# Moving the operands of split f32 matmuls inside SBUF: activations to a multiple of 256 bytes, split weights 64 bytes past one

## The chip, the cores and the metric

The kernel runs on one core of one Trainium2 chip. The metric is the time of one execution on the device in microseconds, as the median of several runs; lower is better. An engine profile of one execution of the kernel before is at hand. Addresses below are bytes within one partition of SBUF, the on-chip memory of 128 partitions from which TensorE reads both operands of a matmul.

## The reference, cut to what matters

The program is three transformer-like layers for 256 tokens of width 1024, all in float32. The first has an attention, a recurrence and a sparse expert layer that gathers rows of two large tables; the second and third each have a mixer and a gated feed-forward layer of width 2816. What matters here are the dense products of the second and third layer:

```python
def swiglu(h, w_gate, w_up, w_down):
    return (jax.nn.silu(h @ w_gate) * (h @ w_up)) @ w_down

def even_layer(x, c, ...):
    h = modulate(rms_norm(x, mix_norm), sh_m, sc_m)
    u = h @ w_in
    ...
    y = jnp.concatenate([y_a, y_b], axis=-1) @ w_out
    x = x + g_m[:, None, :] * y
    hf = modulate(rms_norm(x, ffn_norm), sh_f, sc_f)
    return x + g_f[:, None, :] * swiglu(hf, ffn_w_gate, ffn_w_up, ffn_w_down)

def odd_layer(x, c, ...):
    h = modulate(rms_norm(x, mix_norm), sh_m, sc_m)
    qkv = (h @ w_qkv).reshape(bsz, seq, 3, SB_HEADS, HEAD_DIM)
    ...
    x = x + g_m[:, None, :] * (o @ w_out)
    ...
```

## The kernel before

Activations are kept feature-major: a tensor of [128 partitions, 8 blocks, 256 tokens], so that one matmul holds a block of 128 by 128 weights in the array (the stationary operand) and streams one block of 128 by 256 activations (the streamed operand). The work is cut into units. A unit of a projection makes 256 output features and needs 16 blocks of weights; a feed-forward unit j makes 128 gate and 128 up features (`gate_up`, 16 blocks), and its down part (`down`, 8 blocks) adds the products of the 128 hidden features to all 1024 outputs. `both(j, ...)` runs `gate_up` of unit j and then `down` of unit j - 1, in a loop over the 22 units.

From the first input projection of the second layer on, each product is split: the weights are written as a high part in a reduced format (type fp32r, by ScalarE, `split`, line 756, into `whi`) plus a low part, the rest (by VectorE, line 1269, into `wlo`), and the activations likewise. Three matmuls then take the place of one, in the order of `THREE = ((0, 0), (0, 1), (1, 0))`: high weights by high activations, high weights by low activations, low weights by high activations. I call these a triple. The line of the matmul tells which unit it is:

- L2530 is `gate_up`: it streams `xh` and `yl`, with stationary `whi` and `wlo`.
- L2545 is `down`: it streams `fh` and `fl`, with stationary `dhi` and `dlo`.
- L2113 is `split_features`, the projections: it streams `xh` and `xl`, or `yh` and `yl`. L2498 and L2653 are the first units of the two output projections, with `yh` and `yl`.
- L2146 is `split_rows`, the value part of the query/key/value projection, turned round: it streams `whi` and `wlo` (two blocks of 128 columns) and holds blocks of `xh` and `xl`.
- L2574 and L2575 sum squares over heads: 512 columns of `yh`, then of `yl`, with a stationary block inside `yh`.
- L2076 is `plain_features`, the first unit of each feed-forward layer and of the query/key/value projection, unsplit and 257 columns wide: it streams `plain_xl` or `plain_yh`, which are other names for the memory of `xl` and `yh`.
- L2664 holds and streams blocks of `xh` as filler work between the attention pairs.

The profile leaves buffer numbers out: `whi` stands for `whi0` and `whi1`. In a name like `psum<-yl,whi` the streamed operand comes first for L2530, L2545, L2113 and L2498; in L2146, `whi,xl` streams `whi`. The profile also calls an fp32r operand of a matmul f32.

The order of TensorE's work is written out by hand, with counting semaphores; VectorE and ScalarE split the weights of the units ahead into two sets of buffers, and SyncE's queue loads the weights into `ring`. Layer weights come from HBM once. Tensors are placed one behind the other in the order in which they are declared, each size rounded up to 32 bytes. From the declared sizes the places before and after are:

| tensor | bytes | start before | past a multiple of 256 | start after | past a multiple of 256 |
|---|---|---|---|---|---|
| `xh` | 8192 | 86784 | 0 | 86784 | 0 |
| `fh0`, `fl0`, `fh1`, `fl1` | 1024 each | 145152 | 0 | 145152 | 0 |
| `yh` (`plain_yh`) | 8224, after 8448 | 149248 | 0 | 149248 | 0 |
| `yl` | 8192 | 157472 | 32 | 157696 | 0 |
| `dhi0`, `dlo0`, `dhi1`, `dlo1` | 4096 each | 165664 | 32 | 165952 | 64 |
| `xl` (`plain_xl`) | 8224, after 8448 | 182048 | 32 | 182528 | 0 |
| `whi0`, `wlo0`, `whi1`, `wlo1` | 8192 each | 190272 | 64 | 191040 | 64 |

Within a tensor a block of weights is 512 bytes per partition and a block of 256 activations 1024, so that every block has its tensor's remainder by 256.

Of the kernel before, what the change touches and what calls it, by code (L numbers as in the profile page):

```python
# [23 lines left out]
P = 128  # L24
D = 1024
T = 256
KT = D // P
# [124 lines left out]
def build(nc, xT, cols_d, w_d, alibi_d, masks_d, ident_d, tri_d, blk_d, sbmask_d, iota_d, subk_d, rg_d,  # L152
          u_d, v_d, out):
    with ExitStack() as ctx:
        def sb(name, shape, dt=F32):
            return ctx.enter_context(nc.sbuf_tensor(name, shape, dt))
# [117 lines left out]
        second = sb("second", [P, 12544])  # L274


        plain_x = {}
        for n, shape in [(f"{n}{i}", [P, 256]) for i in (0, 1) for n in ("fh", "fl")] + \
                        [("yh", [P, KT * (T + 1)]), ("yl", [P, KT, T])] + \
                        [(f"{n}{i}", [P, 1024]) for i in (0, 1) for n in ("dhi", "dlo")] + \  # L280
                        [("xl", [P, KT * (T + 1)])] + \
                        [(f"{n}{i}", [P, 2048]) for i in (0, 1) for n in ("whi", "wlo")]:
            if n in ("xl", "yh"):
                with nc.sbuf_tensor("plain_" + n, shape, F32) as plain:
                    plain_x[n] = plain[:, :].rearrange("p (k t) -> p k t", t=T + 1)
            tensor = sb(n, shape)
            S[n] = tensor[:, :, :] if len(shape) == 3 else tensor[:, :]
        for n in ("xl", "yh"):
            S[n] = S[n][:, 0:KT * T].rearrange("p (k t) -> p k t", t=T)
        xl = S["xl"]  # L290
# [179 lines left out]
        PLAIN = {UNIT0["ffn0"]: (3, "xl"), UNIT0["qkv"]: (4, "yh"), UNIT0["ffn1"]: (5, "xl")}  # L470
# [2303 lines left out]
```

## Time and profile before

| what | value |
|---|---|
| runs | 1462.07, 1463.32, 1464.83 us |
| median | 1463.32 us |
| span of the profiled execution | 1462.8 us (its own time is not listed apart) |
| TensorE busy, matmuls | 1345.0 us, 92% of the span, 7640 |
| VectorE busy | 993.6 us, 68% |
| ScalarE busy | 504.0 us, 34% |
| GpSimd busy | 573.9 us, 39% |
| transfers | 454.15 MB, 310 GB/s over the span |

The profile lists for every instruction its start and duration. Matmuls are pipelined, so one's duration reaches into the next one's, and the end is modelled; the pace is the distance from one start to the next. The chain of waits merges neighbouring instructions of one line into one piece with a count, and a piece that follows another without a gap ends where the next one starts, so that a long piece divided by its count gives the pace.

### The profile page before, as it was taken

How to read it: one execution, taken by the hardware profiler on the slowest of the kernel's cores; microseconds unless marked ns; L12 is line 12 of the kernel's file. 1: busy time of each engine (PE TensorE's matmuls, PEld its weight loads, DVE VectorE, ACT ScalarE, POOL GpSimd, SP SyncE). 2: the span in 40 equal slices, each digit the busy share in tenths (PEclk: the TensorE clock that was granted, in tenths of full speed). 3: DMA queues.
4: the chain of work that ended last, by engine and by line, in shares of the span. 5: the costliest groups of instructions: out<-in, count | busy, mean ns of one | idle time of the engine just before them, and what ended most of it. 6: DMA issues, size and time to landing. Idle time of an engine off the chain costs nothing.

```text
span 1462.8 us, 20294 instructions
## 1 busy us (share of the span) xinstructions
PE 1345.0 (92%) x7640; PEld 1018.6 (70%) x7640; DVE 993.6 (68%) x1771; ACT 504.0 (34%) x876; POOL 573.9 (39%) x620
## 2 busy tenths in 40 slices
PE   9999999998887788777888899999999999999998
PEld 8888985544442223222332499999999997999998
DVE  5998889958485676948454477778877456554544
ACT  2222223131112113311111275544435676644442
POOL 2420277777777777777777201122220000000000
PEclk9999999999999999999999999999999999999999
DMA  9967999999999999999999757598883442355440
GB/s 384 356 226 279 378 415 418 418 419 416 419 419 421 419 419 420 420 420 419 419 420 420 293 204 284 193 337 321 323 298 123 175 149 83 124 210 184 172 172 29
DMA packets 114220, 454.15 MB, mean 310 GB/s; under 512 B 12064, under 2 KB 29616, under 8 KB 101088
## 3 DMA queue, kind: packets, MB, share of 16 engines
q0 software_dynamic: 81616, 297.84, 50.6%
q1 hardware_dynamic: 32528, 155.31, 28.6%
q8 instruction: 45, 0.74, 0.2%
q14 instruction: 31, 0.25, 0.0%
HBM read 452.06 MB, written 1.05 MB: 310 GB/s over the span
## 4 chain that ended last, share of the span: by engine, by line
PE 55%; DMA 16%; POOL 14%; issue 6%; DVE 6%; ACT 2%; SPq 0%; DVEq 0%; POOLq 0%; ACTq 0%
PE psum L2530 15%; POOL arena L680 14%; DMA arena<-v_d,arena 10%; PE psum L2113 8%; PE psum L2545 8%; PE psum L2413 6%; DMA arena<-u_d,arena 4%; PE psum L2045 3%; PE psum L2253 2%; DMA arena<-w_ada 2%; PE psum L2061 2%; PE psum L2146 1%; DVE ring L1318 1%; PE psum L2350 1%; PE psum L2391 1%
## 5 line engine op out<-in xcount | busy, mean ns | idle before, releaser
L2413 PE MATMUL psum<-arena 128*128 128x512 f32 x888 | 434.3, 616 | 93.2 <-DMA arena<-v_d,arena 90.4
L1623 DVE CUSTOM_DVE_ANT_0 arena<-arena,psum 128x1024 f32<-128x1024 f32 x227 | 273.4, 1220 | 171.3 <-DMA arena<-u_d,arena 170.6
L2413 PEld LDWEIGHTS psum<-arena 128*128 128x128 f32 x888 | 153.8, 190 | 331.9 <-DMA arena<-v_d,arena 208.2
L680 POOL DMA_INDIRECT arena<-u_d,arena x227 | 216.1, 952 | 93.2 <-issue 62.3
L680 POOL DMA_INDIRECT arena<-v_d,arena x231 | 217.2, 940 | 70.5 <-issue 58.3
L1269 DVE TENSOR_TENSOR wlo<-ring,whi 128x2048 fp32r<-128x2048 f32 x68 | 155.8, 2292 | 80.7 <-ACT whi L756 80.4
L2530 PE MATMUL psum<-xh,whi 128*128 128x256 f32 x672 | 191.8, 285 | 0.5 <-DVE wlo L1269 0.5
L2530 PE MATMUL psum<-yl,whi 128*128 128x256 f32 x672 | 190.7, 284 | 0.0
L2530 PE MATMUL psum<-xh,wlo 128*128 128x256 f32 x672 | 187.5, 279 | 0.0
L937 ACT ACTIVATE arena<-ident,arena 128x128 f32<-128x128 f32 x247 | 83.8, 391 | 233.4 <-PE psum L2413 117.8
L756 ACT ACTIVATE whi<-ring 128x2048 fp32r<-128x2048 f32 x66 | 125.7, 1904 | 19.6 <-PE psum L2113 15.2
L2530 PEld LDWEIGHTS psum<-xh,wlo 128*128 128x128 f32 x672 | 127.7, 190 | 0.0
L2530 PEld LDWEIGHTS psum<-yl,whi 128*128 128x128 f32 x672 | 127.7, 190 | 0.1
L2530 PEld LDWEIGHTS psum<-xh,whi 128*128 128x128 f32 x672 | 126.3, 188 | 0.8 <-DVE wlo L1269 0.7
L695 POOL DMA_DIRECT2D second<-w_ada x64 | 46.3, 724 | 188.8 <-DVE second L1318 109.6
L2545 PE MATMUL psum<-fh,dhi 128*128 128x256 f32 x352 | 99.3, 282 | 2.8 <-DVE fl L1883 2.8
L2545 PE MATMUL psum<-fh,dlo 128*128 128x256 f32 x352 | 99.1, 282 | 0.0
L2545 PE MATMUL psum<-fl,dhi 128*128 128x256 f32 x352 | 99.0, 281 | 0.0
L1296 DVE TENSOR_TENSOR dlo<-ring,dhi 128x1024 fp32r<-128x1024 f32 x44 | 53.9, 1225 | 61.8 <-ACT dhi L787 61.8
L787 ACT ACTIVATE dhi<-ring 128x1024 fp32r<-128x1024 f32 x44 | 46.7, 1062 | 130.6 <-PE psum L2545 130.6
L2113 PE MATMUL psum<-xh,whi 128*128 128x256 f32 x240 | 69.8, 291 | 0.0
L2545 PEld LDWEIGHTS psum<-fh,dhi 128*128 128x128 f32 x352 | 66.4, 189 | 3.5 <-issue 3.5
(348 smaller groups left out, 2405.6 us busy)
## 6 DMA issues: line engine op xcount, KB each, us to landing
ring<-w_ffn SPq DMA_DIRECT2D x44, 1536.0 KB, 6.8
second<-w_ada POOLq DMA_DIRECT2D x64, 384.0 KB, 6.6
arena<-w_ada SPq DMA_DIRECT2D x50, 384.0 KB, 8.1
ring<-w_inproj SPq DMA_DIRECT2D x14, 1024.0 KB, 9.6
ring<-w_qkv SPq DMA_DIRECT2D x12, 1024.0 KB, 4.8
ring<-w_l0in SPq DMA_DIRECT2D x10, 1024.0 KB, 6.4
arena<-w_peerq SPq DMA_DIRECT2D x7, 1024.0 KB, 9.8
sq<-w_ada SPq DMA_DIRECT2D x14, 384.0 KB, 8.2
```

Of the source, the lines that this page charges most:

```text
L680: g.indirect_dma_start(row_buffer(kind, n), None, u_d if kind == "u" else v_d, bass.IndirectOffsetOnAxis(S["idx"][:, n // SLOTS, n % SLOTS ...
L695: g.dma_start(ada2_slot[i % ADA2_RING].rearrange("p (u c) -> p u c", u=2), ada_weights(1, i)).then_inc(row_in[i % ADA2_RING], 16)
L756: a.activation(r32(S[f"whi{w_buffer(g)}"]), slot(g, 0, 2048), ACT.Copy).then_inc(w_hi, 1)
L787: a.activation(r32(S[f"dhi{j % 2}"]), slot(g, 2048, 3072), ACT.Copy).then_inc(d_hi, 1)
L937: a.activation(S["diag"][:, c % DIAGS, :], ident[:, :], ACT.Copy, scale=S["wts"][:, n // SLOTS, n % SLOTS:n % SLOTS + 1]).then_inc(diag_re ...
L1269: v.tensor_tensor(r32(S[f"wlo{w_buffer(g)}"]), slot(g, 0, 2048), S[f"whi{w_buffer(g)}"], ALU.subtract).then_inc(w_lo, 1)
L1296: v.tensor_tensor(r32(S[f"dlo{j % 2}"]), slot(g, 2048, 3072), S[f"dhi{j % 2}"], ALU.subtract).then_inc(d_lo, 1)
L1623: v.tensor_tensor_reduce(row, row, xrow[n // SLOTS], 1.0, 0.0, ALU.mult, ALU.add, S["act"][:, n // SLOTS, n % SLOTS:n % SLOTS + 1]).then_i ...
L2113: ins = t.matmul(bank[g % 2][:, b * T:(b + 1) * T], w(i, b, k), r32((hi, lo)[j][:, k, :]), start=(b == 0 and k == 0 and i + j == 0), stop= ...
L2413: ins = t.matmul(vacc[tt][:, at], S["diag"][:, c % DIAGS, :], row[:, at], start=(n % SLOTS == 0), stop=(n == LAST_PE[tt]))
L2530: ins = t.matmul(bank[g % 2][:, b * T:(b + 1) * T], r32(w[i][:, b, k, :]), r32((xh, S["yl"])[jj][:, k, :]), start=(b == 0 and k == 0 and i ...
L2545: ins = t.matmul(bank[2 + n // 2][:, 256 * (n % 2):256 * (n % 2) + 256], r32(w[i][:, n, :]), r32(S[f"{('fh', 'fl')[jj]}{u % 2}"]), start=( ...
```

## The change

The change pads the two activation buffers that are also used 257 columns wide from 2056 to 2112 elements, and puts three unused tensors of 16, 48 and 16 elements between the buffers. The plain views keep their shape. Nothing else is edited; the same instructions read and write the same tensors at other addresses. The whole diff is:

```diff
+        PLAIN = -(-KT * (T + 1) // 64) * 64
         plain_x = {}
         for n, shape in [(f"{n}{i}", [P, 256]) for i in (0, 1) for n in ("fh", "fl")] + \
-                        [("yh", [P, KT * (T + 1)]), ("yl", [P, KT, T])] + \
+                        [("yh", [P, PLAIN]), ("yl", [P, KT, T]), ("shift0", [P, 16])] + \
                         [(f"{n}{i}", [P, 1024]) for i in (0, 1) for n in ("dhi", "dlo")] + \
-                        [("xl", [P, KT * (T + 1)])] + \
+                        [("shift1", [P, 48]), ("xl", [P, PLAIN]), ("shift2", [P, 16])] + \
                         [(f"{n}{i}", [P, 2048]) for i in (0, 1) for n in ("whi", "wlo")]:
             if n in ("xl", "yh"):
                 with nc.sbuf_tensor("plain_" + n, shape, F32) as plain:
-                    plain_x[n] = plain[:, :].rearrange("p (k t) -> p k t", t=T + 1)
+                    plain_x[n] = plain[:, 0:KT * (T + 1)].rearrange("p (k t) -> p k t", t=T + 1)
```

## Rows read from the trace of the kernel before

**Rows 1.** The page's busy table: us, share of the span, instructions.

```profile
PE 1345.0 (92%) x7640; PEld 1018.6 (70%) x7640; DVE 993.6 (68%) x1771; ACT 504.0 (34%) x876; POOL 573.9 (39%) x620
```

**Rows 2.** Stretches: length, busy PE, PEld, DVE, ACT, POOL (count), clock, DMA, GB/s.

```profile
950.00:1100.00 150.00, 150.00 (x1267) 150.00 (x1267) 119.54 (x123) 62.06 (x70) 37.56 (x52) 1.00 0.88 318
1300.00:1440.00 140.00, 140.00 (x1182) 140.00 (x1181) 69.33 (x66) 58.16 (x66) 0.00 (x0) 1.00 0.44 159
```

**Rows 3.** Chain of waits, second feed-forward layer: start, length, engine, line, count.

```profile
1301.21 5.71 PE psum L2530 x48
1306.91 2.84 PE psum L2545 x24
1309.76 5.70 PE psum L2530 x48
...
1446.50 5.71 PE psum L2530 x48
```

**Rows 4.** Lines view, 1300 to 1440 us: group and count, busy us, mean ns.

```profile
L2530 PE MATMUL psum<-yl,whi 128*128 128x256 f32 x262 | 74.4, 284 | 0.0
L2530 PE MATMUL psum<-xh,whi 128*128 128x256 f32 x263 | 74.3, 282 | 0.0
L2530 PE MATMUL psum<-xh,wlo 128*128 128x256 f32 x262 | 73.1, 279 | 0.0
...
L1269 DVE TENSOR_TENSOR wlo<-ring,whi 128x2048 fp32r<-128x2048 f32 x17 | 39.0, 2292 | 23.4 <-ACT whi L756 23.4
L2545 PE MATMUL psum<-fh,dlo 128*128 128x256 f32 x132 | 37.2, 282 | 0.0
L2545 PE MATMUL psum<-fl,dhi 128*128 128x256 f32 x132 | 37.1, 281 | 0.0
L2545 PE MATMUL psum<-fh,dhi 128*128 128x256 f32 x131 | 36.9, 281 | 0.0
```

**Rows 5.** Tiles `whi`, `dhi`, whole span: count, duration min/median/max ns, first and last start.

```profile
L2530 PE MATMUL psum<-yl,whi x672: 276/284/285, 928.7 to 1451.8; 128*128 128x256 f32 x168
...
L2113 PE MATMUL psum<-xh,whi x240: 277/283/467, 844.9 to 1177.7; 128*128 128x256 f32 x120
...
L2113 PE MATMUL psum<-xl,whi x240: 278/284/285, 845.1 to 1177.8; 128*128 128x256 f32 x120
...
L2113 PE MATMUL psum<-yl,whi x96: 282/284/285, 901.2 to 1265.8; 128*128 128x256 f32 x96
...
L2146 PE MATMUL psum<-whi,xl x64: 276/280/283, 1178.6 to 1205.3; 128*128 128x256 f32 x64
...
L2498 PE MATMUL psum<-yl,whi x16: 283/284/285, 895.5 to 900.8; 128*128 128x256 f32 x16
...
L2653 PE MATMUL psum<-yl,whi x16: 281/283/285, 1228.6 to 1247.0; 128*128 128x256 f32 x16
...
L2545 PE MATMUL psum<-fl,dhi x352: 277/281/286, 935.1 to 1457.5; 128*128 128x256 f32 x176
```

**Rows 6.** Lines L2574 and L2575, 512 columns wide, same columns.

```profile
L2574 PE MATMUL psum<-yh x8: 395/396/396, 1136.9 to 1184.8; 128*128 128x512 f32 x8
...
L2575 PE MATMUL psum<-yl,yh x8: 394/399/401, 1137.1 to 1185.0; 128*128 128x512 f32 x8
```

**Rows 7.** Timeline, one row-form unit, first and last of 48: start, duration.

```profile
1185.24 0.29 PE L2146 MATMUL psum<-whi,xh 128*128 128x256 f32 x1
...
1190.78 0.28 PE L2146 MATMUL psum<-wlo,xh 128*128 128x256 f32 x1
```

**Rows 8.** Line L2076, plain matmuls of 257 columns: count, duration min/median/max ns.

```profile
L2076 PE MATMUL psum<-plain_xl,ring x64: 377/380/383, 919.9 to 1274.5; 128*128 128x257 f32 x64
L2076 PE MATMUL psum<-plain_yh,ring x32: 378/380/383, 1122.2 to 1129.0; 128*128 128x257 f32 x32
```

**Rows 9.** Tile `yl`, its writer on VectorE, same columns.

```profile
L1263 DVE SCALAR_TENSOR_TENSOR yl<-sq,mcol,xh x16: 476/480/486, 926.4 to 1278.0; 128x256 fp32r<-128x256 f32 x16
```

**Rows 10.** Line L2664, filler matmuls on `xh` alone, same columns.

```profile
L2664 PE MATMUL psum<-xh x16: 279/282/333, 1208.8 to 1213.9; 128*128 128x256 f32 x16
```

## The prediction

> **What bounds the kernel now.** I began with the page's busy table: TensorE is busy 92% of the span, and apart from its own weight loads no engine is above 68% [rows 1]. An average says little here, so I next cut the span into stretches. In the two feed-forward stretches (950 to 1100 us and 1300 to 1440 us) TensorE is busy for all of 150 and all of 140 us at a granted clock of 1.00 (the 2.4 GHz level); VectorE, second there, has 119.5 us of work in 150 [rows 2]. There the pace of one matmul after another is the time. The chain of waits says the same: it runs through gate-and-up units of 48 matmuls and down units of 24 with no wait between them [rows 3]. The gather stretch before 850 us runs on row transfers and plain f32 matmuls, which read none of the moved tensors but for the first splits of the input; it should not move.
>
> So the question is how far apart two split matmuls start. From the chain: the unit at 1301.21 us and the one at 1446.50 us are 17 periods apart, 145.29 / 17 = 8.546 us each; 2.84 us of that is the down unit, 5.706 us the gate-and-up unit [rows 3]. A gate-and-up unit is 16 triples (high activation by high weight, low by high, high by low), so a triple takes 356.7 ns, 118.9 per matmul. A down unit is 8 triples, 355.0 ns each, 118.3 per matmul. The durations in the lines view hold a constant tail beyond the spacing, but their differences can be used: in a triple of gate-and-up the high-by-high matmul takes 282 ns, the one that streams the low activations 284, the third 279; the three of down take 281, 281 and 282 [rows 4].
>
> **What the change does, part by part.** No instruction, wait, semaphore or transfer is added, removed or moved: it stays at 7640 matmuls. Only addresses change. Worked out from the declared sizes (the table in the section on the kernel), in bytes past a multiple of 256: `yl` goes from 32 to 0, `xl` and its plain twin from 32 to 0, the down weights from 32 to 64; the high activations stay at 0, the split gate-and-up weights at 64. The arithmetic of the padding is plain (8448 is 33 times 256, and 64 + 192 closes a 256 again), so I give "it does not place what it says" no chance of its own. Four effects have to be priced.
>
> 1. *The low activations as streamed operand, 32 to 0.* This is the term that matters. They are streamed in 672 matmuls of the feed-forward layers and 240 + 96 + 16 + 16 of the projections, 1040 in all [rows 5]. What is 32 bytes off costs, in the present trace, can be read three ways. (a) Against its own neighbours: 284 ns against the mean of 282 and 279, so 3.5 ns [rows 4]. (b) A pair of wide matmuls, 512 columns with the same stationary block, streams `yh` (at 0) in 396 ns and `yl` (at 32) in 399: 3 ns for twice the columns [rows 6]. (c) Whole triples: 356.7 in gate-and-up against 355.0 in down, where both activations are already at 0, so 1.7 ns; or against 353.6 in the row form of the query/key/value projection, which streams the weights (at 64, a multiple of 64 like 0) and holds the activations: 48 matmuls from 1185.24 to 1190.78 us, 5.54 / 47 = 117.9 ns each [rows 7]. That is 3.1 ns. The bounds are 0 and 3.5 ns; I take 3.5, since (a) compares the same shape, unit and weights, and (c)'s second reading gives nearly as much. 1040 x 3.5 = 3.6 us. By 1.7 it would be 1.8 us.
>
> 2. *The down weights as stationary operand, 32 to 64.* The nearest rows are those of (c): the row form, whose stationary blocks lie at 0 in two of three matmuls, has 353.6 ns per triple and down 355.0 with all three at 32. That is 1.4 ns per triple, 352 triples [rows 5], 0.5 us. The bounds are a loss of 1.7 (down becomes as gate-and-up is now: 0.6 us the other way) and a gain of 1.4; I take the gain, the smaller.
>
> 3. *`xl` as stationary operand and as plain operand.* The plain matmuls stream 257 columns from the plain twin of `xl` (at 32) in 380 ns and from that of `yh` (at 0) in 380 [rows 8]: nothing. As stationary block it stands in 64 matmuls [rows 5]; even at (a)'s 3.5 ns that is 0.2 us, at term 2's 0.5 ns per matmul below 0.1. Nothing.
>
> 4. *The writers.* VectorE writes `yl` in 480 ns and the split weights `wlo` (2048 columns at 64) in 2292 [rows 4, 9]. Per column, no row shows a dependence on the start. Even if one gained or lost some per cent, it hides behind TensorE: in the period of 8.546 us VectorE has 119.5 / 150 x 8.546 = 6.8 us of work [rows 2], so 1.7 us is free. If TensorE gets 1% faster, 0.09 us of this goes.
>
> What a matmul saves in the feed-forward stretches goes straight into the end, since nothing there waits for anything but TensorE. In the projections the units also run back to back, but for the 16 low matmuls of the first output unit of the second layer, which wait for the attention pairs; they are worth 0.06 us.
>
> The sum: 3.6 + 0.5 = 4.1 us. The profiled execution has a span of 1462.8 us; the median of the runs shown is 1463.32, 0.5 above it, which I keep as what lies around the span. 1463.3 - 4.1 = 1459.2 us, 0.28% faster.
>
> The SBUF rule that speaks against this: the Trainium skill ("SBUF — State Buffer", in "Door 1: The DMA port swizzle") has 16-byte lines, with a price for crossing into a new one. Each of 0, 32 and 64 is the start of such a line, so by that rule term 1 is 0 and the time stays. The 284 against 279 and 282 [rows 4] speaks for a wider grain, but by little, and the sameness of 380 and 380 [rows 8] speaks for the rule.
>
> **Rivals.**
>
> *N, nothing that can be told.* A matmul that starts late is followed by one that starts early, and only the sum counts: the third of the triple is the shortest of all, 279 against down's 281 [rows 4]. Then term 1 is worth 1.7 ns at most and term 2 nothing or a loss: -1.8 to +0.6 us, 1461.5 to 1463.9; I put it at 1462.5. For it speaks that down, with no activation off by 32, is only 0.5% faster per matmul than gate-and-up. Against it speak (b) and the row form. The Trainium skill ("TensorE: Matmul & The Clock Gate", "Step-by-step: what each phase is for") gives the streamed and the stationary operand read ports of their own, by which the distance between them should not count; that would be this case.
>
> *S, slower.* The mechanism: the early third is only paid back from the late second, and a matmul with activation at 0 and weights at 64 costs in steady state what the first of a triple shows. That first one has a median of 283 ns in the projections [rows 5]. All three at 283 make 849 against 845 per triple, and in down 849 against 844: 1040 x 4 + 352 x 5 = 5.9 us, 1469.2. It decides when that pairing, alone, runs above about 282 ns. For it: 16 filler matmuls in the attention with both operands at 0 have a median of 282, not less than gate-and-up's mean of 281.7 [rows 10]. Against it: the same pairing is also the third of the triple, at 279.
>
> *G, a larger gain.* The distance of 64 bytes is itself what a matmul wants, and the third (279 ns, neither neighbour of it at 32) shows the state that all will have: 845 - 837 = 8 ns per triple and 844 - 837 = 7 in down: 1040 x 8 + 352 x 7 = 10.8 us, 1452.5. Against it: the first of the triple has that distance too, and takes 282. The Trainium skill ("TensorE: Matmul & The Clock Gate", "Back-to-back issue gap") has 109 ns for 256 columns; if the placement closed all of the 118.9 to that, an estimate by that page is some 40 us. No row of a split matmul comes near it.
>
> **How the numbers follow.** My forecast (a gain of 2.3 to 6 us, 1457.3 to 1461.0): 0.42. N: 0.36. S: 0.14. G: 0.08. The bound of what can be told from no change is 0.2%, 2.9 us: below 1460.4 is faster, above 1466.2 slower. Of the forecast's 0.42 about 0.02 lie inside the bound, so faster is 0.40 + 0.08 = 0.48, same 0.36 + 0.02 = 0.38, slower 0.14. The range of 8 in 10 runs from 1454.0 (it leaves out most of G) to 1466.5 (it holds N with both its ends and leaves out S).
>
> **What would show it.** Step 1 is right if, in the gate-and-up units, the low matmul drops from 284 to about 280 ns and the triple from 356.7 to 353 ns, so that the unit takes 5.65 us in the chain instead of 5.71. It is wrong if the low matmul drops and its neighbours rise by as much (N), or if all three stand at 282 or more (S). Step 2 is right if the down unit takes 2.83 us instead of 2.84; G would have it at 2.78. Step 3 is right if the plain matmuls stay at 380 ns, step 4 if the writers keep 480 and 2292 ns and VectorE stays clear of the chain in the feed-forward stretches. Everything before 840 us should stay as it is; if it moves by more than some tenths of a us, the difference between runs is not due to these addresses. What would break the forecast altogether is a dependence on something coarser than 256 bytes, since the weights also move by 768 bytes as a whole; no row here can show that.

## The result and the profile after

| | before | after |
|---|---|---|
| runs | 1462.07, 1463.18, 1463.32, 1464.83 us | 1450.0, 1453.17, 1455.23, 1456.08 us |
| median | 1463.25 us | 1454.2 us |
| ratio, 95% interval | | 0.993 [0.9917, 0.9943] |
| span of the profiled execution | 1462.8 us | 1448.2 us (its own time: 1450.0) |

The change makes the kernel faster by 9.05 us; 4.1 had been forecast. The profiled execution of after is the fastest of its four, so its profile shows a gain of 14.6 us in the span, more than the median. Its four runs lie 6 us apart, those of before 2.8.

The edit shifts the line numbers by one: L2531 is now `gate_up`, L2546 `down`, L2114 the projections. First the busy table and the same two stretches as in [rows 1, 2]:

```profile
PE 1329.8 (92%) x7640; PEld 1002.3 (69%) x7640; DVE 991.9 (68%) x1771; ACT 504.3 (35%) x876; POOL 575.1 (40%) x620
...
950.00:1100.00 150.00, 149.59 (x1286) 148.59 (x1285) 121.49 (x122) 60.85 (x69) 38.20 (x53) 1.00 0.88 319
1300.00:1440.00 140.00, 140.00 (x1238) 140.00 (x1237) 72.09 (x70) 59.48 (x69) 0.00 (x0) 1.00 0.42 151
```

The matmuls are as many, the clock is the same 1.00, and TensorE is as busy as before. But in the same 140 us of the second feed-forward layer 1238 matmuls fit instead of 1182: 4.7% more, where 1% had been forecast. The first layer's stretch gained 1.5%, 1286 against 1267. The chain of waits of after shows the pace itself; it answers to [rows 3]:

```profile
1293.61 5.44 PE psum L2531 x48
1299.05 2.72 PE psum L2546 x24
1301.77 5.44 PE psum L2531 x48
...
1432.33 5.44 PE psum L2531 x48
```

A gate-and-up unit takes 5.44 us, 5.44 / 48 = 113.3 ns per matmul, where it was 118.9; a down unit 2.72 us, also 113.3, where it was 118.3. From 1293.61 to 1432.33 us there are 17 periods of 8.16 us, one like the other. The lines view of 1300 to 1440 us answers to [rows 4]:

```profile
L2531 PE MATMUL psum<-xh,whi 128*128 128x256 f32 x272 | 75.1, 276 | 0.0
L2531 PE MATMUL psum<-yl,whi 128*128 128x256 f32 x272 | 75.1, 276 | 0.0
L2531 PE MATMUL psum<-xh,wlo 128*128 128x256 f32 x272 | 75.1, 276 | 0.0
...
L1270 DVE TENSOR_TENSOR wlo<-ring,whi 128x2048 fp32r<-128x2048 f32 x17 | 39.0, 2293 | 23.5 <-ACT whi L757 23.5
L2546 PE MATMUL psum<-fh,dlo 128*128 128x256 f32 x141 | 38.9, 276 | 0.0
L2546 PE MATMUL psum<-fh,dhi 128*128 128x256 f32 x141 | 38.9, 276 | 0.0
L2546 PE MATMUL psum<-fl,dhi 128*128 128x256 f32 x140 | 38.6, 276 | 0.0
```

All six matmuls stand at 276 ns, below the shortest mean that before had (279). The differences of 284, 282 and 279 within a triple are gone, and so is the difference between the two kinds of unit. But this holds for the second feed-forward layer. The projections of the second layer, earlier in the same execution, show another pace, in the chain and in the tiles:

```profile
842.50 14.14 PE psum L2114 x120
...
860.09 31.09 PE psum L2114 x264
...
L2114 PE MATMUL psum<-xl,whi x240: 276/281/283, 842.5 to 1171.7; 128*128 128x256 f32 x120
```

120 matmuls in 14.14 us and 264 in 31.09 make 117.8 ns. That is the forecast: a triple of 353.4 ns, and a low matmul of 281 where 284 was [rows 5]. So there are two paces after the change, 113.3 and 117.8 ns, where before had one per kind of unit, 118.9 and 118.3. In the first feed-forward layer of this execution both occur, a little over half of its triples at the quick one.

Where the 14.4 us lie that the last `yl` matmul of gate-and-up came earlier (1451.8 us in [rows 5], 1437.4 after): 2.6 us are there already at the first projection (844.9 and 842.3 us), 0.6 come in the projections and the first norm, 2.9 from the start of the first feed-forward layer to the last projection of query, key and value, and 8.3 from there on, nearly all in the second feed-forward layer.

### The profile page after: what moved, and what is told of

It reads as the page before. It is cut to its first block, busy times and chain, and to the rows that moved or that the text cites. A ratio compares the mean times of both kernels' runs of the same rounds, so it can differ in the third digit from the quotient of the medians.

```text
span 1448.2 us, 20294 instructions
## 1 busy us (share of the span) xinstructions
PE 1329.8 (92%) x7640; PEld 1002.3 (69%) x7640; DVE 991.9 (68%) x1771; ACT 504.3 (35%) x876; POOL 575.1 (40%) x620
## 4 chain that ended last, share of the span: by engine, by line
PE 54%; POOL 15%; DMA 15%; issue 7%; DVE 6%; ACT 2%; SPq 0%; DVEq 0%; ACTq 0%
POOL arena L681 15%; PE psum L2531 14%; PE psum L2114 8%; DMA arena<-v_d,arena 7%; PE psum L2546 7%; PE psum L2414 6%; DMA arena<-u_d,arena 6%; PE psum L2046 3%; DMA arena<-w_ada 2%; PE psum L2254 2%; PE psum L2062 2%; DVE wlo L1270 1%; PE psum L2147 1%; PE psum L2351 1%; PE psum L2174 1%
## 5 line engine op out<-in xcount | busy, mean ns | idle before, releaser
L2531 PE MATMUL psum<-xh,whi 128*128 128x256 f32 x672 | 189.2, 281 | 0.9 <-DVE wlo L1270 0.5
L2531 PE MATMUL psum<-xh,wlo 128*128 128x256 f32 x672 | 186.4, 277 | 0.0
L2531 PE MATMUL psum<-yl,whi 128*128 128x256 f32 x672 | 186.4, 277 | 0.0
L2531 PEld LDWEIGHTS psum<-xh,whi 128*128 128x128 f32 x672 | 126.6, 188 | 2.2 <-DVE wlo L1270 1.8
L2531 PEld LDWEIGHTS psum<-xh,wlo 128*128 128x128 f32 x672 | 126.4, 188 | 0.0
L2531 PEld LDWEIGHTS psum<-yl,whi 128*128 128x128 f32 x672 | 126.3, 188 | 0.1
L2546 PE MATMUL psum<-fh,dhi 128*128 128x256 f32 x352 | 97.9, 278 | 3.5 <-DVE fl L1884 3.5
L2546 PE MATMUL psum<-fl,dhi 128*128 128x256 f32 x352 | 97.6, 277 | 0.0
L2546 PE MATMUL psum<-fh,dlo 128*128 128x256 f32 x352 | 97.6, 277 | 0.0
L2114 PE MATMUL psum<-xh,whi 128*128 128x256 f32 x240 | 69.5, 289 | 0.0
L2546 PEld LDWEIGHTS psum<-fh,dhi 128*128 128x128 f32 x352 | 66.2, 188 | 4.2 <-issue 4.2
```

The costliest lines, as they stand in the source:

```text
L2114: ins = t.matmul(bank[g % 2][:, b * T:(b + 1) * T], w(i, b, k), r32((hi, lo)[j][:, k, :]), start=(b == 0 and k == 0 and i + j == 0), stop= ...
L2531: ins = t.matmul(bank[g % 2][:, b * T:(b + 1) * T], r32(w[i][:, b, k, :]), r32((xh, S["yl"])[jj][:, k, :]), start=(b == 0 and k == 0 and i ...
L2546: ins = t.matmul(bank[2 + n // 2][:, 256 * (n % 2):256 * (n % 2) + 256], r32(w[i][:, n, :]), r32(S[f"{('fh', 'fl')[jj]}{u % 2}"]), start=( ...
```

## The experiments

Each timed experiment stands against runs of the kernel before on the same chip. Where a unit's pace is given, it is the piece of the chain divided by its count. In the short diffs a line without a sign is from the changed kernel.

**1. The operands by themselves.** A kernel made for measuring runs bursts of 48 split matmuls in triples with activations and weights at every pair of remainders in steps of 32 bytes, each burst after a pause:

```python
for i in range(48): ins = t.matmul(at(i), W(i, 64), A(i, 0, 0), start=(i == 0), stop=(i == 47))
```

`W(i, b)` is a block of split weights at a remainder of b bytes, `A(i, a, b)` a block of high activations at a or of low ones at b.

> A kernel that leaves out the whole computation: it copies x to the output and runs bursts of 48 split matmuls (128 columns of weights held, 256 columns streamed, triples as in a unit), each burst after a short pause, with the activations at 0 to 224 and the weights at 0 to 224 bytes past a multiple of 256 in steps of 32, all 64 pairs, and eight more pairs with high activations at 0 and low ones at 32; three bursts each. Theory grid: the quick pace (113.3 ns from start to start) shows wherever both operands lie on multiples of 64, 16 of 64 pairs, and never elsewhere, where it is 117.8 to 119. Theory distance: the quick pace shows where weights and activations are 64 apart, whatever the activations' own place, that is in 8 of 64 pairs, and equal places are the worst (119.5). Theory of the prediction (a line more to fetch for an activation off 64, no second pace): 117.8 where both are multiples of 64, 118.3 with weights off, 118.9 or more with activations off, 113 nowhere.

Rows of its timeline: start, length, line, count. A burst's length is about 0.19 us for the first matmul, 46 paces, and 0.28 us for the last one's duration.

```profile
45.17 5.98 PE L236 MATMUL psum<-act_t,wt_t 128*128 128x256 f32 x48 [0.47 <-ACT pad L207]
57.96 5.89 PE L242 MATMUL psum<-act_t,wt_t 128*128 128x256 f32 x48 [0.46 <-ACT pad L207]
...
159.94 5.98 PE L290 MATMUL psum<-act_t,wt_t 128*128 128x256 f32 x48 [0.46 <-ACT pad L207]
172.77 5.89 PE L296 MATMUL psum<-act_t,wt_t 128*128 128x256 f32 x48 [0.47 <-ACT pad L207]
...
351.32 5.70 PE L380 MATMUL psum<-act_t,wt_t 128*128 128x256 f32 x48 [0.47 <-ACT pad L207]
```

L236 has both operands at 0, L290 both at 64: 5.98 us, 120 ns per matmul, in both. L242 has activations at 0 and weights at 64, L296 64 and 128: 5.89 us, 117.8. L380 has 192 and 0, again a distance of 64, and takes 5.70: 113.8 in the mean, 113.3 once it has settled. Over all 64 pairs it is the distance (weights less activations, by 256) that orders the paces; where each operand lies changes the pace only at 64, 96, 192 and 224, between two values:

| distance in bytes | 0 | 32 | 64 | 96 | 128 | 160 | 192 | 224 |
|---|---|---|---|---|---|---|---|---|
| ns per matmul | 119.7 to 119.9 | 118.2 | 117.8, at one place 113.8 | 118.7 to 118.8, at two places 117.3 | 118.6 to 118.8 | 119.8 to 120.0 | 117.8 or 113.3 | 116.7 or 117.8 |

These are means from the second to the last start of a burst; after some ten matmuls a burst at distance 0 stands at 120.0 and the quick one at distance 64 at 113.3. With high activations at 0, low ones at 32 and weights at 64, as before has in gate-and-up, the burst ran at 119.0 ns; the kernel's own unit had 118.9. The theory of the grid falls with L290, and the prediction's with the 113.3 ns. The theory of the distance has the order, but not all: of its 8 pairs at 64 one had the quick pace, and 160, which it did not name, is no better than 0.

**2. The activations alone.** The down weights stay at 32:

```diff
-                        [("yh", [P, PLAIN]), ("yl", [P, KT, T]), ("shift0", [P, 16])] + \
+                        [("yh", [P, PLAIN]), ("yl", [P, KT, T]), ("shift0", [P, 8])] + \
...
-                        [("shift1", [P, 48]), ("xl", [P, PLAIN]), ("shift2", [P, 16])] + \
+                        [("shift1", [P, 56]), ("xl", [P, PLAIN]), ("shift2", [P, 16])] + \
```

> The low activations moved as in the change (yl and xl at 0), the down weights left at 32, the gate-and-up weights at 64. Theory grid or distance, with the pace of each unit by its own operands: gate-and-up units can run at 113.3 or 117.8, down units stay at 118.3, and a unit's pace is chosen anew after each down unit; 1456 to 1460 us. Theory that one pace is carried over from unit to unit and broken by a unit off the grid: gate-and-up units at 117.8, none at 113.3; 1460 us. The prediction's step 1 (3.6 us from the low activations): 1459.6 us.

It takes 1455.09 us (1452.55 to 1457.69), ratio 0.9935 [0.9914, 0.9955]: nearly the whole gain. The chain of its second feed-forward layer:

```profile
1303.38 2.84 PE psum L2546 x24
1306.22 5.44 PE psum L2531 x48
```

Gate-and-up has the quick pace, 113.3; down keeps 118.3, unit by unit between the quick ones. So the quick pace need not be carried over from unit to unit: it comes back behind the slower down units. The theory of a carried pace falls, and the prediction's step 1 alone, priced at 3.6 us, gave 8.8.

**3. The down weights alone.** They go to 64, `yl` and `xl` stay at 32:

```diff
-                        [("yh", [P, PLAIN]), ("yl", [P, KT, T]), ("shift0", [P, 16])] + \
+                        [("yh", [P, PLAIN]), ("shifty", [P, 8]), ("yl", [P, KT, T]), ("shift0", [P, 8])] + \
...
-                        [("shift1", [P, 48]), ("xl", [P, PLAIN]), ("shift2", [P, 16])] + \
+                        [("shift1", [P, 56]), ("xl", [P, PLAIN]), ("shift2", [P, 8])] + \
```

> The down weights moved as in the change (to 64), the low activations left at 32. Pace by a unit's own operands: down units at 113.3 or 117.8, gate-and-up units unchanged at 118.9; 1458 to 1462.5 us. Pace carried over: down at 117.8, 1462.5 us. The prediction's step 2: 1462.8 us.

It takes 1462.87 us (1461.43 to 1464.62), ratio 0.999 [0.9981, 1.0]. In the chain gate-and-up has 5.71 us as before and down 2.83, 117.9 ns. Here down shows the slow pace, which is the size that term 2 of the forecast had (0.5 us); the time itself, 1.0 us less, can't be told from no change. In the second feed-forward layer of after the same units ran at 113.3.

**4. All split weights at the same remainder as the activations.** The three shifts are left out:

```diff
-                        [("yh", [P, PLAIN]), ("yl", [P, KT, T]), ("shift0", [P, 16])] + \
+                        [("yh", [P, PLAIN]), ("yl", [P, KT, T])] + \
...
-                        [("shift1", [P, 48]), ("xl", [P, PLAIN]), ("shift2", [P, 16])] + \
+                        [("xl", [P, PLAIN])] + \
```

> As the change, but all split weights at 0 past a multiple of 256 instead of 64, so that activations and weights have the same remainder. Theory grid: as the change, units at 113.3 or 117.8, 1450 to 1456 us. Theory distance: no unit at 113.3, 118 to 119.5 everywhere (the filler matmuls with both operands at 0 stood at 118 to 120), 1460 to 1466 us.

It takes 1467.92 us (1466.16 to 1471.47), ratio 1.0027 [1.0017, 1.0038]: slower than before, with every operand on a multiple of 256. Its chain:

```profile
1302.66 5.76 PE psum L2531 x48
1308.42 2.88 PE psum L2546 x24
```

That is 120.0 ns in both kinds of unit, as in the burst at distance 0, and more than the theory of the distance had said (119.5 at most, 1466 us at most); the theory of the grid falls. What helps is not that each operand lies on an even place but where the two lie to each other.

**5. Finer distances, and what stands before the burst.** Activations at 0, weights from 0 to 248 in steps of 8; each burst after a pause, right behind 12 split matmuls with weights at 32, or right behind 4 plain f32 matmuls:

```python
open_(n)
for i in range(4): t.matmul(pre(), raw[:, 128 * i:128 * i + 128], hT[:, i, :], start=(i == 0), stop=(i == 3))
for i in range(48): ins = t.matmul(at(i), W(i, 64), A(i, 0, 0), start=(i == 0), stop=(i == 47))
```

> A kernel that leaves out the whole computation and runs bursts of 48 split matmuls as the first such kernel did, activations at 0, weights at 0 to 248 past a multiple of 256 in steps of 8, each burst begun in three ways: after a pause, directly behind 12 split matmuls with weights at 32, and directly behind 4 plain f32 matmuls; twice each. Theory that the distance sets which paces exist and the beginning of a burst picks one: 113.3 ns shows near distances of 64 and 192 and in some beginnings only, 117.8 in the others; 120 at distance 0 whatever the beginning. Rival, the distance alone sets the pace: one pace for each distance in all three beginnings, and 64 gives 117.8 in all (then the 113.3 of the changed kernel comes from something else in it).

The three bursts with weights at 64 (after a pause, behind split matmuls, behind plain ones):

```profile
95.54 5.70 PE L264 MATMUL psum<-act_t,wt_t 128*128 128x256 f32 x48 [0.47 <-ACT pad L207]
...
311.92 5.62 PE L369 MATMUL psum<-act_t,wt_t 128*128 128x256 f32 x48
...
564.17 6.00 PE L497 MATMUL psum<-act_t,wt_t 128*128 128x256 f32 x48
```

The first matmul of a burst takes 0.19, 0.12 and 0.31 us here before the next one starts; after some matmuls the spacing settles at 113.3, 113.3 and 117.8 ns. So one distance can have two paces, and a burst keeps the one that it settles on in its first matmuls. The rival, one pace for each distance, falls. The kind of beginning alone does not say which pace it will be: in experiment 1 the same distance and places (L242), after a pause of 0.46 us where it is 0.47 here, settled near 117.8 in all three repetitions, and here at 113.3 in both. At 192 two repetitions of one burst differ as well: 113.3 and 117.8 after a pause, and again behind plain matmuls. A distance of 8 gave 115.6 after all three beginnings, 88 gave 113.3 or 116.7, and 232 gave the slowest, 123.2 behind split matmuls against 117.6 otherwise.

**6 and 7. The weights at 192 and at 224.** Only the lengths of the shifts change, here for 192:

```diff
-                        [("yh", [P, PLAIN]), ("yl", [P, KT, T]), ("shift0", [P, 16])] + \
+                        [("yh", [P, PLAIN]), ("yl", [P, KT, T]), ("shift0", [P, 48])] + \
...
-                        [("shift1", [P, 48]), ("xl", [P, PLAIN]), ("shift2", [P, 16])] + \
+                        [("shift1", [P, 16]), ("xl", [P, PLAIN]), ("shift2", [P, 48])] + \
```

> As the change, with all split weights at 192 past a multiple of 256, that is 64 before an activation's place instead of 64 past it. If what counts is 64 to either side: units at 113.3 or 117.8, 1450 to 1457 us. If only 64 past gives the quick pace: all units at 117.7 to 117.8, 1459 us.

> As the change, with all split weights at 224 past a multiple of 256. In the table of bursts that distance held 116.65 ns in five of eight places of the activations and every time it was repeated. If the bursts carry over: all units at 116.6 to 116.7, that is 2.2 ns less than before in 3120 matmuls and 1.7 in 1056, 8.7 us: 1455 us, and less spread between runs than the change (6 us). If a second pace exists there too, units below 116.

With 192 it takes 1459.36 us (1458.38 to 1460.54), ratio 0.9971 [0.9962, 0.9981]; nine in ten triples of its units run at 117.8 ns, the rest at 113.3. So 64 before an activation's place gives the quick pace too, but seldom, and the time is the 1459 of the other theory. A kernel that has the slow pace nearly everywhere thus takes what had been forecast for the change, 1459.2. With 224 it takes 1457.74 us (1456.21 to 1458.83), ratio 0.9958 [0.9942, 0.9975]; the units of the second feed-forward layer take 5.60 us, 116.7 ns, as the burst had. But that pace was not the only one: about half of the first feed-forward layer ran at 120.0 ns, and most of the projections ahead of it at 117.8, so that the 1455 us expected were missed.

**8 and 9. The weights at 8 and at 88.** The split weights become slices of two larger tensors, which allows any offset, here 8 bytes:

```diff
+                        [("yh", [P, PLAIN]), ("yl", [P, KT, T]), ("dsplit", [P, 4 * 1024 + 64]),
+                         ("xl", [P, PLAIN]), ("wsplit", [P, 4 * 2048 + 64])]:
...
+        for i, n in enumerate(("dhi0", "dlo0", "dhi1", "dlo1")):
+            S[n] = S["dsplit"][:, 2 + 1024 * i:2 + 1024 * i + 1024]
+        for i, n in enumerate(("whi0", "wlo0", "whi1", "wlo1")):
+            S[n] = S["wsplit"][:, 2 + 2048 * i:2 + 2048 * i + 2048]
```

> The change as it is, but the split weights of both kinds lie 8 bytes past a multiple of 256 instead of 64; nothing is left out of the computation. In the burst of 48 matmuls by itself a distance of 8 bytes gave 115.5 ns per matmul after every beginning, while 64 gave 113.3 or 117.8. Theory of the two paces (the distance decides which paces there are, the beginning of a unit picks one): there is only one pace here, so every unit should run at 115.5 ns: 3.4 ns less than before for some 3100 matmuls of gate-and-up and the projections, 2.9 less for 1056 of down, 13.6 us in all, 1449.6 us, with hardly any spread between runs; gate-and-up units of 5.54 us. Rival (the weights must start on a line of 16 or 32 bytes, and the burst was an accident of its own tensors): no better than the change, 1454 us or more, units of 5.65 us or longer.

> The change, with the split weights of both kinds 88 bytes past a multiple of 256 instead of 64; nothing is left out of the computation. In the burst by itself 88 gave 113.3 ns after a pause and behind split matmuls, 116.7 behind plain ones. Theory of the two paces: each unit at 113.3 or at 116.7 ns, so between 4100 x 2.2 = 9.0 us less than before (1454.3) and 4100 x 5.6 = 23 us less (1440.3); the likeliest is a mixture near 1447, and the spread between runs stays some 5 us. Rival (what counts is a start on a multiple of 64 bytes, with the quick pace there alone): no unit at 113.3, all at 116.7 or slower, 1454.3 us or more.

With 8 it takes 1454.51 us (1453.29 to 1456.08), ratio 0.9938 [0.9921, 0.9955]. The pace came out as expected, the time did not: 8.9 us less, not 13.6. The units (the edit moves the lines by two more):

```profile
1300.91 2.77 PE psum L2548 x24
1303.69 5.55 PE psum L2533 x48
```

2.77 / 24 = 115.4 and 5.55 / 48 = 115.6 ns. Of the 4.7 us that are missing 1.0 lies in the value part of query, key and value, which streams the weights and holds the activations: it slowed from 117.8 to 123.2 ns, 192 x 5.4. Turning the operands round turns the distance round, to 248; but the bursts had 117.8 there, so this alone does not explain it. Some 2.6 lie in the first feed-forward layer: from its first to its last gate-and-up matmul it gained 2.3 us (183.2 to 180.8), where the pace would have given 5.0 (experiment 11 has the likely cause). I can't place the rest.

With 88 it takes 1451.7 us (1448.92 to 1456.9), ratio 0.9922 [0.9892, 0.9951]. Its second feed-forward layer ran at 113.3 but for its first unit, about half of the projections at 113.3, and half of the first feed-forward layer at a third pace that its bursts had not shown, 120.0. The expectation of two paces missed this one; its middle value of 1447 was 4.7 us too low. The rival by which the quick pace needs a multiple of 64 falls.

**10. Distances between those of 5.** The same kernel with 4, 12, 20 and so on to 252:

> A measurement by itself: bursts of 48 split matmuls, the activations at a multiple of 256 bytes, the weights 4, 12, 20 and so on to 252 bytes past one, each after a pause, behind 12 split matmuls and behind 4 plain ones; all of the reference's computation is left out, so its time is no time of the kernel. Theory of the two paces: most distances have more than one pace, at 113.3 at best and 120 at worst, and the beginning picks; distances that have a single pace at 115.5 or below lie next to 8 (4 and 12). Rival (the paces belong to lines of 16 bytes): 4 and 12 equal 0, so 120.0, and 68 and 76 equal 64.

The bursts with weights at 76, after a pause, behind split and behind plain matmuls:

```profile
101.89 5.68 PE L267 MATMUL psum<-act_t,wt_t 128*128 128x256 f32 x48 [0.45 <-ACT pad L207]
...
320.06 5.63 PE L373 MATMUL psum<-act_t,wt_t 128*128 128x256 f32 x48
...
572.97 5.82 PE L501 MATMUL psum<-act_t,wt_t 128*128 128x256 f32 x48
```

All three settle at 113.3 ns; the plain one's 5.82 us stands against 6.00 with weights at 64. 52 did the same; no other distance did in all three beginnings. Both parts of the rival fall: 4 gave 118.3 and 12 gave 116.5 to 117.2, not 120.0, and 68 gave 118.3 in all three. The expectation for the neighbours of 8 fell as well, and 120 was not the worst: 204 gave 113.3 after a pause, and 123.4 and 119.9 in the two repetitions behind split matmuls.

**11. The weights at 76.** As experiment 8, with 19 elements in place of 2.

> The change, with the split weights of both kinds 76 bytes past a multiple of 256 instead of 64; nothing is left out of the computation. In the bursts by themselves 76 gave 113.3 ns per matmul after all three beginnings, 64 only after some. Theory of the two paces, with a floor in the first feed-forward stage (its period went no lower than about 8.36 us in the change, on a chain that leaves TensorE for the splits of ScalarE and VectorE, while the second feed-forward stage reached 8.16): all units at 113.3; the matmuls would give 3120 x 5.6 + 1056 x 5.0 = 22.7 us, of which the floor takes back 22 x 0.2 = 4.4: 18.3 less than before, 1445 us, with a spread of less than 2 us between runs. Rival 1 (no floor): 22.7 less, 1440.6. Rival 2 (the kernel has more beginnings than the three of the burst, and some of them pick a slow pace here as well, as 88 bytes met 120.0 which its bursts never showed): a mixture, 1450 to 1455 us, spread 5 us.

It takes 1447.46 us (1446.69 to 1449.11), ratio 0.9893 [0.9877, 0.991]: 16.2 us less than before and 7.8 less than the change in experiment 12, whose runs were taken beside these, with a spread of 2.4 us. In its profile the gate-and-up, down and projection units all have a matmul every 113.3 ns, apart from pauses and the first few matmuls behind one:

```profile
1304.57 2.72 PE psum L2548 x24
1307.29 5.44 PE psum L2533 x48
```

Rival 2, a mixture, falls, and so does rival 1, as the time lies 6.9 us above it. The value part stands at 119.9 ns here against 117.8 in the change, 192 x 2.1 = 0.4 us of the 2.5 by which the expectation was too low.

The floor in the first feed-forward layer that this expectation speaks of is read from the chain of the change, at 1001 to 1021 us:

```profile
1001.51 2.73 PE psum L2546 x24
1004.27 1.07 ACT dhi L788
1005.50 1.00 issue
1006.51 1.01 DVE second L1319
1007.52 0.34 DVE second L1881
1008.21 1.92 ACT whi L757
1010.15 2.30 DVE wlo L1270
1012.49 5.72 PE psum L2531 x48
1018.22 2.73 PE psum L2546 x24
1020.98 1.07 ACT dhi L788
```

Before, the chain stayed on TensorE from 948 to 1105 us and had such splits only ahead of this and behind it. Here it leaves TensorE at the end of a down unit, whose weights' buffer ScalarE may then write again; it goes through the splits of ScalarE and VectorE, with a second piece of VectorE's work on `second` between them, and comes back to TensorE at the next gate-and-up unit but one. From 1004.27 to 1020.98 us are 16.71 us for two units, 8.36 each. At the slow pace TensorE itself needs 5.65 + 2.83 = 8.48, so the loop is hidden; at the quick pace it needs 8.16, and the loop is late by 0.2 us per unit. In the second feed-forward layer VectorE has 72 us of work in 140 instead of 121 in 150 (windows above), the loop is shorter, and the period is 8.16. With the weights at 76 all units of both layers have the same pace, and the difference stays: the first layer's periods are 8.27 to 8.43 us, the second's 8.16. That the loop sets this period is read from the chain; I did not shorten the loop itself to prove it.

**12. The change once more.**

> The change itself once more, as it is. Theory of the two paces: the units of this execution run at 113.3 or 117.8 ns and at nothing between, but the sections that run at the one or the other differ from the first profile of the change; median within 1450 to 1457 us, spread some 5 us. Rival (the pace belongs to the place in the program: second feed-forward stage quick, projections slow): the same sections at the same paces as in the first profile.

1455.23 us (1450.08 to 1458.94), ratio 0.9939 [0.992, 0.9958]. The chain of this execution, in the projections and both feed-forward layers:

```profile
843.03 13.62 PE psum L2114 x120
860.11 30.01 PE psum L2114 x264
...
991.36 2.83 PE psum L2546 x24
994.19 5.46 PE psum L2531 x48
...
1301.27 5.65 PE psum L2531 x48
1306.92 2.83 PE psum L2546 x24
```

It is the same program, and the sections have changed places: the projections at 113.5 and 113.7 ns, which were slow in the first profile, and the second feed-forward layer at 117.7 and 117.9, which was quick, for all of its 22 units. From that layer's first gate-and-up matmul to the last down unit this costs 6.6 us (181.76 against 175.17, from the starts). The rival, by which the pace belongs to the place in the program, falls. A difference of this size is enough for the spread of 6 us that the runs of the change have; that it makes all of that spread is not shown, as only two of these runs have a profile, and experiment 4, with one pace nearly throughout, has a spread of 5.3 us too.

This execution also shows how little it takes. At 994 us the pace goes from 117.8 to 113.3 without a pause in the chain: the first starts of the gate-and-up unit lie 122, 114, 124 and 118 ns apart, and from there on it is 113 to 114. At 1019 us it goes back in the same way, with one distance of 123 ns between starts and 118 from there on. Both fall on the first matmuls of a unit.

## Why the prediction was wrong

**The step that failed** is the sum's term 1, and with it term 2: "The bounds are 0 and 3.5 ns; I take 3.5" per low matmul, and 1.4 ns per triple in down. The bounds were read from differences between rows of before, as if the best that a triple could reach were already in that profile. A triple without the offset of 32 measured 353.4 ns at one pace, which is this forecast, and 340 ns (3 x 113.3) at another that before never shows. In the second case the terms are 16.7 ns per triple and 355.0 - 340 = 15.0 in down. Experiment 2, term 1 by itself, took 8.8 us off, not 3.6. By 4.1 us the forecast has the change at the slow pace throughout; experiment 6, which is nearly that, took 1459.36 us. Which share is quick differed between the two executions with a profile, and the median gained 9.05.

**What counts** was put at "32 bytes off" a grid, as a price of each operand alone. The runs show the distance between the two: at distance 0 everything lies on the grid and takes 120.0 ns (experiment 4). A dependence on something coarser than 256 bytes, which the prediction could not rule out, is not needed: the weights of experiments 4 and 6 lie within 320 bytes of those of the change, and the bursts keep both operands in the same two tensors. The prediction's reading (b), the wide pair, was no evidence of an offset's price: `yl` went to 0 and 398 against 396 ns remain. The rows answer to [rows 6], and then to the plain matmuls of [rows 8], the writer of [rows 9] and the filler of [rows 10], which keep their durations:

```profile
L2575 PE MATMUL psum<-yh x8: 393/396/396, 1131.3 to 1178.6; 128*128 128x512 f32 x8
...
L2576 PE MATMUL psum<-yl,yh x8: 397/398/398, 1131.6 to 1178.9; 128*128 128x512 f32 x8
...
L2077 PE MATMUL psum<-plain_xl,ring x64: 377/380/383, 916.7 to 1267.7; 128*128 128x257 f32 x64
...
L1264 DVE SCALAR_TENSOR_TENSOR yl<-sq,mcol,xh x16: 471/477/485, 923.2 to 1271.2; 128x256 fp32r<-128x256 f32 x16
...
L2665 PE MATMUL psum<-xh x16: 278/282/334, 1202.7 to 1207.7; 128*128 128x256 f32 x16
```

**Term 3** held: plain matmuls 380 ns before and after. **Term 4** held for the writers, 477 and 2293 ns where 480 and 2292 stood. That VectorE stays clear of the chain did not hold: at the quick pace it enters the chain in the first feed-forward layer. The reserve of 1.7 us per period was VectorE's idle time; the loop over two engines and two buffers had less, 8.546 - 8.36 = 0.19 us.

**N** fell: the triples did get shorter. **S** fell for this change, since with the pairing of 0 and 64 alone all three matmuls of a triple have 281 or 276 ns of duration and not 283; but its sign, filler matmuls of distance 0 that are no quicker, was a true one, as experiment 4's 1467.92 us shows. **G** came nearest in the mechanism, "the distance of 64 bytes is itself what a matmul wants", and in the time, 1452.5; I gave it 0.08. It had only part of it: 64 is not special, as 52 and 76 kept to the quick pace better. What I held against it, that the first of the triple has that distance too and takes 282 ns, was no evidence: inside a triple that repeats, one matmul's duration contains its neighbours' delay, and the three together keep one pace. G's size was not right either: it expected one state of 349 ns per triple, and there are two, 340 and 353. That their mixture comes out near its 1452.5 is luck.

**What should not move** did: the first projection starts 2.6 us earlier in the first profile of after. In the profiles of the timed experiments and of the two kernels it lies between 842.3 and 845.6 us, with 842.8 in the repetition of the change, so this lies within the scatter of the gather stretch from one execution to the next and is no part of the gain.

The two rules that the prediction weighed: by the 16-byte lines of the Trainium skill ("SBUF — State Buffer", "Door 1: The DMA port swizzle"), as the prediction applied them, one multiple of 16 bytes would do as well as another; distances of 0, 64 and 192 gave 120.0 down to 113.3 ns here, and 76, which is no such multiple, was the best. By the two independent read ports of TensorE ("TensorE: Matmul & The Clock Gate", "Step-by-step: what each phase is for" in the Trainium skill) the distance should not count, the prediction said; the bursts and experiment 4 show that the pace follows it, so for the pace the measurement decides against that.

What stays open is why. The runs show that the distance decides which paces there are, and that a pace once picked holds at least to the end of its unit or to a pause; what at the beginning picks it, why the distance counts at all, and why 52 and 76 kept to the quick pace in all bursts, they do not show. That 76 does so in the whole kernel rests on one profile and four times.

## What to carry to other kernels

Where TensorE runs such split matmuls back to back on changing weights, place the stationary and the streamed operand by their distance from each other. Measure the distance in a burst with the kernel's own order and with several beginnings, and then in the kernel: 224 and 88 ran there in part at 120.0 ns, which their bursts had not shown. The best distance tried in the kernel was worth 1.1%, the worst 0.3% the other way. A spread between runs that grows after a change is a result: look in the profile for stretches of the same code at two paces, and take the profile more than once, before taking the median for a size. When a bound gets quicker by a few per cent, look for the loop through the other engines' buffers that stood just behind it, since an idle share (VectorE's 1.7 us per period) says little about how long that loop is (0.19 us of reserve here, taking the loop to be the cause).

## What was not expected of the hardware

- The pace of split matmuls (128 by 128 held, 256 columns streamed, clock 1.00) went from 113.3 to 123.2 ns per matmul (distances of 64 and 232, behind the same split matmuls in the bursts of experiment 5) by addresses alone.
- One distance can have several paces: 64 bytes 113.3 or 117.8 ns, 88 bytes 113.3, 116.7 or 120.0. A pace can hold through the 22 units of a layer (1266 to 1448 us in the repetition), and it can change between two units without a pause (994 us).
- Of the distances that are multiples of 32, two are to be avoided: the same remainder by 256, with 119.7 to 119.9 ns in all eight places, and 160 bytes apart, with 119.8 to 120.0.
- Plain f32 matmuls of 257 columns stood at 380 ns of duration for either placement.
